# Sums of squares taken by ScalarE from rows in natural layout, latents copied out of PSUM unscaled, and the core's own tile of tokens put first, in a hybrid attention layer on eight cores

## The chip, the cores and the metric

The kernel runs on the 8 cores of one Trainium2 chip. Each core computes the output of its own 128 tokens and writes nothing that another core reads. The metric is the device time of the slowest core, in microseconds (us). Five engines of a core are spoken of: TensorE (PE, matrix products), VectorE (DVE), ScalarE (ACT), GpSimd (POOL) and SyncE (SP), whose queue issues nearly all loads.

## The reference, cut to what matters

```python
h = rms_norm(x, g_in)                     # 1024 tokens x 2048
proj = h @ w_in                           # one projection, split by columns
# a: sliding window attention, 16 heads of 64, 2 key/value heads
# b: latent attention: c = rms_norm(b_ckv) @ b_w_kv_up -> keys and values of 4 heads,
#    one rotary key of 64 columns for all heads
# m: cross attention to 256 memory tokens, mem = rms_norm(mem) @ m_w_kv
mixed = concat(out_a * silu(gate_a), out_b * silu(gate_b), out_m * silu(gate_m))
return x + mixed @ w_o
def rms_norm(x, g):
    return x * rsqrt(mean(x * x) + EPS) * g      # EPS = 1e-6, all in float32
```

A core needs the latent keys and values (branch b) of all 1024 tokens, since its tokens look back at earlier ones, but everything else only for its 128 own tokens, for 64 tokens ahead of them (the window) and for the 256 memory tokens.

## The kernel before

Every product is made as three products of a "hi" and a "lo" part in float32r. ScalarE makes the hi part (a copy), VectorE the lo part (raw minus hi), so each operand of TensorE passes ACT and then DVE.

**The latent stage** is the loop `for t in range(TT)` that every engine runs in its own copy, with TT = 8 tiles of 128 tokens. TensorE's iteration `t` is: the product of x tile `t` with `kvr` (48 matmuls of 320 columns: 256 for the latent `c`, 64 for the rotary key), with transposes in between (`turn_latent(t - 1)`, `turn_keys(t - 2)`); then `up(t - 1)`, 12 matmuls that turn the latent of the tile before into keys and values; then pieces `STEP[t]` to `STEP[t + 1]` of the weight stream `w`, 0, 4, 4, 4, 4, 5, 5 and 5 of them. These are 512 KB each and belong to the projections of the core's own tokens. After the loop the remaining pieces follow, up to 119, with the attention steps put between them at fixed piece numbers.

ACT's iteration `t` stands in this order: `high(n)` for the first pieces (up to `MID[t]`), `latent_high(t - 1)` (the hi part of the turned latent), `high(n)` for the rest, `x_high` of the next tile's first half, `latent_out(t)` (the copies of `c` and the rotary key out of PSUM), `up_out(t - 1)`, `x_high` of its second half. DVE follows in the same order with `low(n)`, `latent_low(t - 1)`, `x_low`, and the norms. TensorE's `up(t - 1)` waits for `latent_low(t - 1)`. So whatever stands ahead of `latent_high` on ACT stands ahead of `up` on TensorE.

**The factor of the norm.** `rms_norm(x)` is applied after the product, as a factor by token. Its sum of squares over 2048 columns is made by GpSimd from the transposed tile: `square` multiplies a half tile by itself, `sum_up` folds the 8 blocks of 128 columns into one, and `sum_squares` on TensorE adds over partitions with 4 (for memory 8 per half, in all 32) matmuls against two columns of ones. `token_mean` on DVE copies the sums out, `token_root` on POOL makes the factor, and `latent_out` uses it as `scale`. `latent_norm` on DVE then normalizes the latent ahead of its transpose.

**Loads.** SP issues them in one list (`load_x`, `load_kvr`, `load_w`). `w_raw` has RAW = 6 buffers: `load_w(n)` waits until piece n - 6 was used (`w_used`). `load_x` waits in the same way for `x_used`, with three buffers. The loads of one queue begin in the order of the list.

**After the latent stage** the memory tiles are gained (`gain`) and split (`mem_low`) by POOL, which then folds their squares (L526). TensorE takes the memory tokens' sums of squares after piece 53 (`T_MEM`).

Of the kernel before, what the change touches and what calls it, by code (L numbers as in the profile page):

```python
# [14 lines left out]
P = 128  # L15
# [55 lines left out]
SUMS = [("x", t, h) for t in range(3) for h in range(2)] + [("o", 0, 0), ("x", 3, 0), ("x", 3, 1), ("o", 0, 1)]  # L71
SUMS += [("x", t, h) for t in (4, 5) for h in range(2)] + [("p", 0, 0)]
SUMS += [("x", t, h) for t in (6, 7) for h in range(2)] + UNITS[-4:]
TILES = [("x", t) for t in range(5)] + [("o", 0), ("x", 5), ("p", 0), ("x", 6), ("x", 7)]
TILES += [("m", 0), ("m", 1)]
GAINED = [u for u in UNITS if u[0] != "x"]

ACT_SQUARES = [("o", 0, 0), ("o", 0, 1), ("x", 1, 0), ("x", 1, 1)] + GAINED[2:]
POOL_SQUARES = [u for u in UNITS if u not in ACT_SQUARES]
UNIT = {u: i for i, u in enumerate(UNITS)}  # L80
SUM = {u: i for i, u in enumerate(SUMS)}
TILE = {t: i for i, t in enumerate(TILES)}
XS = 6
XRAW, XHI = 3, 2
OWN, PREV, MEM0 = TT, TT + 1, TT + 2
# [15 lines left out]
T_KEYS, T_UP, T_Q, T_LAST, T_AK, T_AQ, T_MQ, T_MEM, T_KM = 31, 35, 38, 42, 50, 53, 49, 53, 67  # L101
# [3 lines left out]
ROWS = (("a_g_q", AD), ("a_g_k", AD), ("b_g_cq", BQR), ("b_g_ckv", BKVR), ("m_g_q", MD), ("invf", 32),  # L105
# [23 lines left out]
def layer(nc, io):  # L129
    with ExitStack() as ctx:  # L130
# [49 lines left out]
        rr = small("rr", [P, S_ALL])  # L180
        st = small("st", [P, 5, AH + BH + MH])
# [1607 lines left out]
```

## Time and profile before

| what | us |
|---|---|
| median of 3 runs, without the profiler | 467.93 (467.19 to 469.47) |
| profiled execution, span of the slowest core (core 3) | 489.3 |
| profiled execution, span of the fastest core (core 4) | 472.7 |
| busy in that span: PE, DVE, ACT, POOL | 419.4, 323.6, 229.8, 203.2 |
| loaded and stored by DMA | 81.4 MB, 166 GB/s over the span |

All times read from the trace are of core 3 in one profiled execution. Its span is 21.4 us above the median of the runs. The page gives no more than 0.5 us ahead of the first instruction, so the span is the profiled execution's own time. A matmul's duration depends on the clock that TensorE was granted (the column PEclk, 1.00 for 2.4 GHz, 0.50 for 1.2 GHz; a mean between them stands for a stretch of less than full speed).

### The profile page before, as it was taken

The page shows a single profiled execution, that of the slowest core. Times are in us where ns is not written, and L with a number is a line of the kernel's source. Part 1 is how long each engine was busy: PE and PEld are TensorE (multiplying, and loading weights), DVE is VectorE, ACT ScalarE, POOL GpSimd, SP SyncE. Part 2 cuts the span into 40 slices and gives each one's busy share as a digit, 9 for nine tenths or more (in the row PEclk, how much of TensorE's full clock was granted, in tenths as well). Part 3 has the DMA queues.
Part 4 walks back from the last instruction along what each step waited for, and adds up shares of the span by engine and source line. Part 5 has one row for each costly group of instructions (what it writes and reads, how often), then busy time and mean ns, then how long its engine had stood idle before and what let it go on. Part 6 is the DMA issues. An engine that isn't in the chain of part 4 may idle for free.

```text
span 489.3 us, 6249 instructions; the slowest of 8 cores (472.7 to 489.3 us)
## 1 busy us (share of the span) xinstructions
PE 419.4 (86%) x1832; PEld 342.2 (70%) x1832; DVE 323.6 (66%) x362; ACT 229.8 (47%) x339; POOL 203.2 (42%) x184
## 2 busy tenths in 40 slices
PE   0797978799479999969847899899999999889995
PEld 0786867687469989757525568868877888677673
DVE  1867795978655385698888930656466656495674
ACT  3764423335434354639801460433454666464652
POOL 2779786877788463399991000110000102020000
PEclk9875989699968888876875787688877788778889
DMA  7989727154614341897811132023454547968893
GB/s 186 305 214 302 239 68 214 44 158 164 153 43 130 129 142 74 255 284 247 245 45 43 53 121 86 1 86 129 129 173 130 168 134 225 310 213 280 289 302 144
DMA packets 22497, 81.44 MB, mean 166 GB/s; under 512 B 2752, under 2 KB 2880, under 8 KB 22208
## 3 DMA queue, kind: packets, MB, share of 16 engines
q1 hardware_dynamic: 22320, 81.02, 53.4%
q8 instruction: 16, 0.26, 0.2%
q14 instruction: 17, 0.14, 0.1%
q10 hardware_dynamic: 144, 0.02, 0.0%
HBM read 79.98 MB, written 1.05 MB: 166 GB/s over the span
## 4 chain that ended last, share of the span: by engine, by line
PE 49%; POOL 20%; DMA 10%; issue 7%; DVE 5%; ACT 3%; SPq 2%; POOLq 1%; ACTq 0%; DVEq 0%
PE ps L1338 12%; PE ps L1339 11%; PE ps L1340 11%; DMA w_raw<-in_w 7%; POOL sq L529 5%; DMA x_raw<-in_xT 3%; POOL sq L515 3%; POOL rr L544 3%; POOL xs L536 3%; PE ps L1551 2%; POOL ss L542 2%; PE ps L1525 2%; PE ps L1596 1%; PE ps L1524 1%; PE ps L1594 1%
## 5 line engine op out<-in xcount | busy, mean ns | idle before, releaser
L947 DVE TENSOR_TENSOR w_lo<-w_raw,w_hi 128x1024 fp32r<-128x1024 f32 x119 | 165.5, 1408 | 55.1 <-ACT w_hi L641 53.7
L641 ACT ACTIVATE w_hi<-w_raw 128x1024 fp32r<-128x1024 f32 x119 | 123.1, 1055 | 55.1 <-DMA w_raw<-in_w 44.4
L1338 PE MATMUL ps<-w_hi,own_hi 128*128 128x512 f32 (+1 forms) x144 | 63.4, 440 | 6.3 <-DVE w_lo L947 6.3
L542 POOL TENSOR_SCALAR ss<-ss 128x1 f32<-128x1 f32 (+6 forms) x37 | 17.4, 469 | 107.8 <-DVE ss L997 55.0
L1338 PE MATMUL ps<-kvr_hi,x_hi 128*128 128x320 f32 x128 | 46.6, 364 | 18.0 <-DVE kvr_lo L958 15.0
L1340 PE MATMUL ps<-w_lo,own_hi 128*128 128x512 f32 (+1 forms) x144 | 60.4, 419 | 0.0
L1339 PE MATMUL ps<-w_hi,own_lo 128*128 128x512 f32 (+1 forms) x144 | 60.4, 419 | 0.0
L631 POOL TENSOR_TENSOR attn<-attn,gate 128x512 f32<-128x512 f32 x4 | 7.9, 1970 | 96.7 <-DVE attn L1160 71.1
L1339 PE MATMUL ps<-kvr_hi,x_lo 128*128 128x320 f32 x128 | 44.5, 348 | 0.0
L1340 PE MATMUL ps<-kvr_lo,x_hi 128*128 128x320 f32 x128 | 44.5, 347 | 0.0
L1338 PEld LDWEIGHTS ps<-kvr_hi,x_hi 128*128 128x128 f32 x128 | 28.9, 226 | 20.4 <-issue 20.2
L1338 PEld LDWEIGHTS ps<-w_hi,own_hi 128*128 128x128 f32 x144 | 31.5, 219 | 15.4 <-issue 10.6
L1338 PE MATMUL ps<-w_hi,mem_hi 128*128 128x512 f32 x64 | 30.9, 482 | 10.2 <-DVE w_lo L947 10.2
L529 POOL TENSOR_TENSOR sq<-sq 128x512 f32<-128x512 f32 (+1 forms) x28 | 37.8, 1351 | 2.9
L544 POOL TENSOR_TENSOR rr<-ss,mhalf 128x1 f32<-128x1 f32 (+6 forms) x37 | 36.7, 992 | 5.5 <-POOL ss L542 0.2
L1340 PEld LDWEIGHTS ps<-w_lo,own_hi 128*128 128x128 f32 x144 | 31.3, 218 | 6.0
L1339 PEld LDWEIGHTS ps<-w_hi,own_lo 128*128 128x128 f32 x144 | 31.7, 220 | 4.8
L1338 PE MATMUL ps<-w_hi,mixT_hi 128*128 128x512 f32 x64 | 28.9, 452 | 5.9 <-DVE w_lo L947 5.7
L953 DVE TENSOR_TENSOR x_lo<-x_raw,x_hi 128x1024 fp32r<-128x1024 f32 x16 | 21.0, 1312 | 18.0 <-ACT x_hi L651 14.4
L1339 PE MATMUL ps<-w_hi,mem_lo 128*128 128x512 f32 x64 | 29.2, 457 | 0.0
L1339 PEld LDWEIGHTS ps<-kvr_hi,x_lo 128*128 128x128 f32 x128 | 29.0, 227 | 0.2
L515 POOL TENSOR_TENSOR sq<-x_raw 128x1024 f32<-128x1024 f32 x13 | 26.2, 2012 | 7.1 <-DMA cols<-in_cols 6.3
(254 smaller groups left out, 835.2 us busy)
## 6 DMA issues: line engine op xcount, KB each, us to landing
w_raw<-in_w SPq DMA_DIRECT2D x119, 512.0 KB, 5.0
x_raw<-in_xT SPq DMA_DIRECT2D x16, 512.0 KB, 5.1
kvr_raw<-in_w_kvr SPq DMA_DIRECT2D x4, 640.0 KB, 11.3
mem_raw<-in_memT SPq DMA_DIRECT2D x4, 512.0 KB, 8.7
own_raw<-in_xoT SPq DMA_DIRECT2D x2, 512.0 KB, 14.9
up_raw<-in_w_kv_up SPq DMA_DIRECT2D x1, 1024.0 KB, 12.5
x_nat<-in_x SPq DMA_DIRECT2D x1, 1024.0 KB, 9.9
out_y<-y SPq DMA_DIRECT2D x4, 256.0 KB, 4.1
```

Of the source, the lines that this page charges most:

```text
L515: g.tensor_tensor(squares_of(unit), flat, flat, ALU.mult).then_inc(x_squared, 1)
L529: steps.did(g.tensor_tensor(s[:, 0:n], s[:, 0:n], s[:, n:2 * n], ALU.add))
L536: g.tensor_tensor(xs[:, u % XS, 0:width], s[:, 0:n], s[:, n:2 * n], ALU.add).then_inc(xs_ready, 1)
L542: steps.did(g.tensor_scalar(ss[0:rows_, a:b], ss[0:rows_, a:b], 1.0 / width, EPS, ALU.mult, ALU.add))
L544: g.tensor_tensor(rr[0:rows_, a:b], ss[0:rows_, a:b], mhalf[0:rows_].to_broadcast([rows_, b - a]), ALU.pow).then_inc(done, 1)
L641: a.activation(w_hi[:, n % SPLIT, :], w_raw[:, n % RAW, :], ACT.Copy).then_inc(hi_ready, 1)
L947: v.tensor_tensor(w_lo[:, n % RAW, :], w_raw[:, n % RAW, :], w_hi[:, n % SPLIT, :].bitcast(F32), ALU.subtract).then_inc(lo_ready, 1)
L953: v.tensor_tensor(lo_of(unit), raw_of(unit), hi_of(unit).bitcast(F32), ALU.subtract).then_inc(x_lo_ready, 1)
L1338: mm(out, a_hi, b_hi, start=start, stop=False)
L1339: mm(out, a_lo, b_hi, start=False, stop=False)
L1340: return mm(out, a_hi, b_lo, start=False, stop=stop)
L1525: ins = mm(ps[:, 4 + half, :], qrT[0:BR, h, :], krT[0:BR, keys], start=False, stop=True)
```

## The change

1. `square`, `sum_up`, `unit_square`, `sum_squares` and `token_mean` are gone. Instead every tile is loaded a second time, as rows in natural layout (`load_natural`, two halves of 128 x 1024, `XN` = 2 buffers), and ACT squares it with a running sum per row (`natural_square`). So 8 tiles, the 64 window tokens and 2 memory tiles are loaded again, 22 loads. Their sources `x_rows`, `prev_rows` and `mem_rows` are new inputs.
2. The latent and the rotary key are copied out of PSUM with no scale. The mean square of x, times EPS, is added to that of the latent in place of EPS (`token_floor`, `latent_root`, `key_root`, `rotary_root`), which gives the same normalized value. The gain `g_ckv` goes into the weights `up_hi` and `up_lo`; `latent_norm` is gone, and the latent's factor is applied to the values (`vB`) only.
3. The order of the tiles differs by core: its own tile is tile 0, and the mask by chunk is permuted to match. The factor of its own tokens is then that of tile 0.
4. X tiles alternate between PSUM banks 2 and 3, `turn_latent` stands at k = 3 and no longer at k = 11, and squares of the memory tiles are ACT's. The own tile is still loaded a second time in transposed form (`own_raw`).

The diff, cut to its core:

```diff
+            def load_natural(i, h):
+                u = NAT[(i, h)]
+                wait(sp, xn_summed, u - XN + 1)
+                part = slice(1024 * h, 1024 * h + 1024)
...
+                sp.dma_start(to, of).then_inc(xn_loaded[u % XN], 16)
...
             sp.dma_start(up_raw[:], io["w_kv_up"]).then_inc(up_loaded, 16)
+            load_natural(0, 0)
+            load_natural(0, 1)
             load_x(2, 0)
...
                 for n in range(RAW + STEP[t], RAW + STEP[t + 1]):
                     load_w(n)
+                if t + 1 < TT:
+                    load_natural(t + 1, 0)
+                    load_natural(t + 1, 1)
+                if t == 3:
+                    load_natural(PREV, 0)
+                    load_natural(PREV, 1)
...
             for n in range(RAW + STEP[TT], NPIECE):
                 load_w(n)
+                if n - RAW in (T_UP, T_UP + 1):
+                    sp.wait_ge(aq_ms, 1)
+                    for h in range(2):
+                        load_natural(MEM0 + n - RAW - T_UP, h)
...
+            def natural_square(i, h):
+                u = NAT[(i, h)]
+                n = CHUNK if i == PREV else P
+                act.wait_ge(xn_loaded[u % XN], 16 * (u // XN + 1))
+                a.activation(xn[0:n, u % XN, :], xn[0:n, u % XN, :], ACT.Square,
+                             accum_out=sx[0:n, 2 * i + h:2 * i + h + 1]).then_inc(xn_summed, 1)
...
             def latent_out(t):
                 act.wait_ge(x_used, 2 * t + 2)
-                act.wait_ge(rs_ready, rs_count("x", t))
                 wait(act, c_turned, t - 1)
-                a.activation(c_nat[:, t % 2, :], ps[:, X_BANK(t), 0:BKVR], ACT.Copy, scale=col("x", t)).then_inc(c_kept, 1)
+                a.activation(c_nat[:, t % 2, :], ps[:, X_BANK(t), 0:BKVR], ACT.Copy).then_inc(c_kept, 1)
...
                 latent_out(t)
+                if t + 1 < TT:
+                    x_high(("x", t + 1, 1))
                 if t >= 1:
                     up_out(t - 1)
...
+                if t + 1 < TT:
+                    natural_square(t + 1, 0)
+                    natural_square(t + 1, 1)
+                if t == 3:
+                    natural_square(PREV, 0)
+                    natural_square(PREV, 1)
...
             def turn_latent(t):
-                pe.wait_ge(c_normed, t + 1)
+                pe.wait_ge(c_kept, 2 * t + 2)
...
-                if n == T_MEM:
-                    sum_squares("m", 0)
-                    sum_squares("m", 1)
```

The order on SP, before, from the first loads of `w` to those of iteration 2; `x2` is a count of equal rows:

```order
L445 DMA w_raw<-in_w 128x1024 x6
L462 DMA prev_raw<-in_xpT 128x1024
L463 DMA posi<-in_positions 128x10
L464 DMA masks<-in_masks 128x208
L437 DMA x_raw<-in_xT 128x1024 x2
L445 DMA w_raw<-in_w 128x1024 x4
L437 DMA x_raw<-in_xT 128x1024 x2
L445 DMA w_raw<-in_w 128x1024 x4
L437 DMA x_raw<-in_xT 128x1024 x2
```

And the same stretch of SP's list now (`xn` is the buffer of natural rows):

```order
L425 DMA w_raw<-in_w 128x1024 x6
L454 DMA prev_raw<-in_xpT 128x1024
L455 DMA posi<-in_positions 128x9
L456 DMA masks<-in_masks 128x208
L435 DMA xn<-in_x_rows 128x1024 x2
L417 DMA x_raw<-in_xT 128x1024 x2
L425 DMA w_raw<-in_w 128x1024 x4
L435 DMA xn<-in_x_rows 128x1024 x2
L417 DMA x_raw<-in_xT 128x1024 x2
L425 DMA w_raw<-in_w 128x1024 x4
L435 DMA xn<-in_x_rows 128x1024 x2
```

Two natural loads stand behind the last `w` load of each iteration and ahead of the x loads of the next.

ACT, before, from the end of iteration 0 into iteration 1 (`cT_hi` is `latent_high`, `up_hi` and `own_hi` are hi parts of the up weights and of the own tile):

```order
L677 ACTIVATE junk,ss<-c_nat 128x256
L651 ACTIVATE x_hi<-x_raw 128x1024
L789 ACTIVATE up_hi<-up_raw 128x2048
L651 ACTIVATE own_hi<-own_raw 128x1024 x2
L683 ACTIVATE cT_hi<-ps 128x256
L641 ACTIVATE w_hi<-w_raw 128x1024 x4
L651 ACTIVATE x_hi<-x_raw 128x1024
```

And now:

```order
L673 ACTIVATE junk,ss<-c_nat 128x256
L647 ACTIVATE x_hi<-x_raw 128x1024
L782 ACTIVATE up_hi<-up_raw,cols 128x1024 x2
L659 ACTIVATE xn,sx<-xn 128x1024 x2
L647 ACTIVATE own_hi<-own_raw 128x1024 x2
L659 ACTIVATE xn,sx<-xn 128x1024 x2
L679 ACTIVATE cT_hi<-ps 128x256
L637 ACTIVATE w_hi<-w_raw 128x1024 x4
```

The squares of tile 0 (first L659 row) and of tile 1 (second) now stand ahead of the first `cT_hi`.

ACT now at the end of iteration 3 and the start of iteration 4, where the window rows come in as well:

```order
L685 ACTIVATE k_nat<-ps 128x512
L687 ACTIVATE vB<-ps,rr 128x512
L659 ACTIVATE xn,sx<-xn 128x1024 x2
L659 ACTIVATE xn,sx<-xn 64x1024 x2
L637 ACTIVATE w_hi<-w_raw 128x1024
L679 ACTIVATE cT_hi<-ps 128x256
L637 ACTIVATE w_hi<-w_raw 128x1024 x3
```

Before, the L659 rows were not there, and the copy `x_hi` stood behind `k_nat`. Elsewhere in the loop the two squares stand in the same place, between `vB` and the next iteration's first `w_hi`.

## Rows read from the trace of the kernel before

**Rows 1.** Chain that ended last, shares by engine.
```profile
PE 49%; POOL 20%; DMA 10%; issue 7%; DVE 5%; ACT 3%; SPq 2%; POOLq 1%; ACTq 0%; DVEq 0%
```

**Rows 2.** Stretches: length, busy PE, PEld, DVE, ACT, POOL; PEclk, DMA share, GB/s.
```profile
60.00:140.00 80.00, 59.72 (x300) 52.01 (x299) 60.43 (x59) 28.12 (x47) 63.15 (x58) 0.87 0.43 125
200.00:220.00 20.00, 15.61 (x67) 12.18 (x65) 18.17 (x24) 9.14 (x13) 14.54 (x16) 0.79 0.98 292
```

**Rows 3.** PE in time: start, length, line, tiles, [idle before <- what ended it].
```profile
45.00 0.77 PE L1338 MATMUL ps<-up_hi,cT_hi 128*128 128x512 f32 x1 [1.46 <-DVE cT_lo L1008]
...
54.72 0.30 PE L1338 MATMUL ps<-kvr_hi,x_hi 128*128 128x320 f32 x1
...
123.33 0.38 PE L1338 MATMUL ps<-kvr_hi,x_hi 128*128 128x320 f32 x1 [0.96 <-ACT kr_all L675]
...
143.38 0.51 PE L1338 MATMUL ps<-up_hi,cT_hi 128*128 128x512 f32 x1
...
160.60 0.33 PE L1338 MATMUL ps<-kvr_hi,x_hi 128*128 128x320 f32 x1
...
170.27 0.43 PE L1338 MATMUL ps<-up_hi,cT_hi 128*128 128x512 f32 x1
...
181.30 0.33 PE L1338 MATMUL ps<-kvr_hi,x_hi 128*128 128x320 f32 x1
...
190.44 0.43 PE L1338 MATMUL ps<-up_hi,cT_hi 128*128 128x512 f32 x1
...
203.06 0.43 PE L1367 MATMUL ps<-ident,c_nat 128*128 128x128 f32 x2
```

**Rows 4.** Loads by window of issue: KB each, median us from issue to landing.
```profile
w_raw<-in_w SPq DMA_DIRECT2D x1, 512.0 KB, 5.6
w_raw<-in_w SPq DMA_DIRECT2D x1, 512.0 KB, 4.3
masks<-in_masks SPq DMA_DIRECT2D x1, 104.0 KB, 13.1
DMA to landing us min/median/max: 3.1/5.0/13.3
```

**Rows 5.** SP's queue in time.
```profile
35.92 0.76 SPq L464 DMA_DIRECT2D masks<-in_masks  x1
54.96 0.33 SPq L445 DMA_DIRECT2D w_raw<-in_w  x1
```

**Rows 6.** Groups by line: count, busy us, mean ns, idle before.
```profile
L641 ACT ACTIVATE w_hi<-w_raw 128x1024 fp32r<-128x1024 f32 x119 | 123.1, 1055 | 55.1 <-DMA w_raw<-in_w 44.4 <-PE ps L1340 10.7
L947 DVE TENSOR_TENSOR w_lo<-w_raw,w_hi 128x1024 fp32r<-128x1024 f32 x119 | 165.5, 1408 | 55.1 <-ACT w_hi L641 53.7 <-DVE cq L975 0.2 <-DVE sin L979 0.2
```

**Rows 7.** DVE in time, at 111 and between 252 and 269 us.
```profile
111.89 1.21 DVE L947 TENSOR_TENSOR w_lo<-w_raw,w_hi 128x1024 fp32r<-128x1024 f32 x1
...
113.16 0.41 DVE L1008 TENSOR_TENSOR cT_lo<-ps,cT_hi 128x256 fp32r<-128x256 f32 x1
...
252.30 2.28 DVE L947 TENSOR_TENSOR w_lo<-w_raw,w_hi 128x1024 fp32r<-128x1024 f32 x1
254.50 1.25 DVE L415 TENSOR_TENSOR tab_one<-cos,rows 128x32 f32<-128x32 f32 x1
...
268.56 0.18 DVE L415 TENSOR_TENSOR tab_one<-cos,rows 128x32 f32<-128x32 f32 x1
```

**Rows 8.** PE in time, between 255 and 309 us.
```profile
255.04 0.77 PE L1338 MATMUL ps<-w_hi,mem_hi 128*128 128x512 f32 x1 [6.64 <-DVE w_lo L947]
...
263.76 0.77 PE L1338 MATMUL ps<-w_hi,mem_hi 128*128 128x512 f32 x1 [3.53 <-DVE w_lo L947]
...
301.62 0.58 PE L1359 MATMUL ps<-ones,sq_mem 128*128 128x2 f32 x4
...
308.28 0.45 PE L1496 MATMUL ps<-ident,a_tmp 128*128 128x128 f32 x1 [1.29 <-DVE st L1132]
```

**Rows 9.** The stretch behind the sums of the memory tiles, columns as rows 2.
```profile
308.30:314.00 5.70, 5.70 (x26) 5.60 (x27) 4.88 (x6) 3.01 (x5) 0.76 (x3) 0.50 0.01 3
```

More of the change, by code:

```diff
@@ new lines, in token_root, with latent_root @@
+            def token_root(i, rows_=P):
+                s = slice(0, rows_)
+                col = slice(S_RS + i, S_RS + i + 1)
+                steps.did(g.tensor_scalar(ss[s, col], ss[s, col], EPS, 1.0, ALU.add, ALU.mult))
+                steps.settle()
+                g.tensor_tensor(rr[s, col], ss[s, col], mhalf[s], ALU.pow).then_inc(rs_ready, 1)
+            def latent_root(t):
+                pool.wait_ge(c_squared, t + 1)
+                c = slice(S_C + t, S_C + t + 1)
+                steps.did(g.tensor_scalar(ss[:, c], ss[:, c], 1.0 / BKVR, floor_x[:, t:t + 1], ALU.mult, ALU.add))
+                steps.settle()
+                steps.did(g.tensor_scalar(floor_c[:, t:t + 1], ss[:, c], EPS, None, ALU.mult))
+                g.tensor_tensor(rr[:, c], ss[:, c], mhalf[:], ALU.pow).then_inc(c_root, 1)
+                steps.settle()
@@ L617, in _ @@
                 mem_low(u)
-            for u in UNITS[-4:]:
-                sum_up(u)
-            token_root("m", 0)
-            token_root("m", 1)
+            for t in range(2):
+                token_floor(MEM0 + t)
+                token_root(MEM0 + t)
             root(S_KM, S_KM + 2 * MH, MD, km_ms, 1, km_root)
@@ L1240, in _ @@
                     x_low(("x", 1, 1))
-                latent_norm(t)
                 if t >= 1:
@@ L1246, in _ @@
                 if t == 0:
-                    dve.wait_ge(up_hi_ready, 1)
-                    v.tensor_tensor(up_lo[:], up_raw[:], up_hi[:].bitcast(F32), ALU.subtract).then_inc(up_lo_ready, 1)
+                    for k in range(2):
+                        dve.wait_ge(up_hi_ready, k + 1)
+                        v.scalar_tensor_tensor(out=up_lo[:, k, :], in0=up_raw[:, k, :], scalar=g_ckv[:, k:k + 1],
+                                               in1=up_hi[:, k, :].bitcast(F32), op0=ALU.mult, op1=ALU.subtract
+                                               ).then_inc(up_lo_ready, 1)
                     x_low(("o", 0, 0))
@@ L1768 @@
         chunk = 2 * c + np.arange(P) // CHUNK
-        mask_b = np.where(np.arange(NCHUNK)[None] <= chunk[:, None], 0.0, MASKED)
+        order = [c] + [t for t in range(TT) if t != c]
+        key_chunks = np.array([2 * t + i for t in order for i in range(2)])
+        mask_b = np.where(key_chunks[None] <= chunk[:, None], 0.0, MASKED)
         key_chunk = 2 * c - 1 + np.arange(KEYS_A) // CHUNK
@@ L1772 @@
         mask_a = np.where((key_chunk[None] >= 0) & (back >= 0) & (back <= 1), 0.0, MASKED)
-        p_own, p_prev = pos[own], pos[prev]
+        p_prev = pos[prev]
         mine = {
             "xoT": tile_T(x0[own]), "xpT": tile_T(x0[prev]), "x": x0[own],
-            "positions": np.concatenate([pos.reshape(TT, P).T, p_own[:, None],
+            "xT": np.stack([tile_T(x0[t * P:(t + 1) * P]) for t in order]),
+            "x_rows": x0.reshape(TT, P, D)[order], "prev_rows": x0[prev],
+            "positions": np.concatenate([pos.reshape(TT, P)[order].T,
                                          np.concatenate([p_prev, p_prev])[:, None]], 1),
```

269 lines of the change are left out of this document (89 added, 180 removed).

## The prediction

> **What bounds the kernel now.** I read the chain of waits first, by engine: GpSimd holds 20% of a chain that is otherwise TensorE's [rows 1], although POOL is idle for most of the kernel. Then the stretches: from 60 to 140 us PE is busy 59.7 of 80 us and POOL 63.2 [rows 2]. Then TensorE in order of time [rows 3]. The reader is to see the period of the latent loop. Tile 2 begins at 54.7 us and tile 5 at 123.3: 22.9 us for an iteration. Tiles 6 and 7 begin at 160.6 and 181.3, the loop ends at 203.1. So the last three take 37.3, 20.7 and 21.8 us. In the early ones PE waits for POOL's sums; in the last two it is busy throughout. Last I read the loads [rows 4, 5], since the change adds 22 of them.
>
> **What goes.** The squares and folds of POOL leave the chain. If nothing took their place, PE would set the early period. From one `up` to the next tile it needs 9.7 us (45.0 to 54.7 [rows 3]); the tile and its transposes take about as long as from 160.6 to 170.3, 9.7 us, and less at full clock. That is 19.4 us at most, not 22.9, and about 15 us fewer in iteration 5: some 25 us over the stage.
>
> **What comes in its place.** ACT reaches the squares of tile t at the end of its iteration t - 1, and everything of iteration t stands behind them: the hi parts of the next pieces and `latent_high(t - 1)`, for which `up(t - 1)` waits. The two natural loads stand in SP's list behind the iteration's last `load_w`, and that one waits until PE has used the iteration's last piece. So neither can be issued before PE begins tile t, at a time I call T. The cover of the old scheme, six buffers of `w` loaded ahead, is gone for ACT. Its chain from T:
>
> - Last `w` load issued at T + 0.3 (54.96 against 54.72 [rows 3, 5]), landing 5.6 us later; in iteration 6 it was 4.3 [rows 4].
> - Two natural loads of 524 KB queue behind it. At the 292 GB/s of a stretch with DMA 98% busy [rows 2] that is 1.8 us each, so the second has landed at T + 9.5.
> - Its square: an ACT operation of this size takes 1.06 us [rows 6]: T + 10.6.
> - One hi part 1.0, its lo part 1.2, the latent's hi and lo 0.4 each, partly overlapped, with hand-overs of 0.3 [rows 6, 7]: `up` starts at T + 13.5 with one piece ahead of it (iteration 3), T + 14.7 with two (2 and 5).
> - Iteration 4 also waits for the window rows. With two buffers their loads are not issued before the squares of tile 4 are done, and with a landing of at least 3.1 us [rows 4] and a square behind it this adds 4.2: T + 17.7.
> - Iteration 6: landing 4.3, and the hi parts of the query latent with their copies on ACT add 0.4: T + 13.8. Iteration 7: landing 5.0, the median of all [rows 4], T + 14.1.
>
> PE would be at `up` by T + 8 to T + 9.7, so it waits 4 us or more each time. From `up` on I take the rows: 9.7 us for iterations 2 to 4, 17.2, 11.0 and 12.6 for 5, 6 and 7 (143.4 to 160.6, 170.3 to 181.3, 190.4 to 203.1 [rows 3]). The 9.7 contains matmuls at the low clock after a wait; the other three were run without a wait, and for each I add 1 us for a stretch at 1.2 GHz (after such waits the profile granted 0.50 [rows 9]).
>
> The start: `masks` is issued at 35.9 and lands at 49.0 [rows 4, 5]. The loads of tile 0's rows fill a gap of the queue and shift nothing; those of tile 1 wait for ACT's first square and land behind `masks`, at 52.6. Two squares, of which one is hidden, hi and lo of the latent: the first `up` at 54.5, not 45.0. Tile 2 then begins at 64.2, 9.5 late.
>
> Sum of the loop: T(2) = 64.2. T(5) = 64.2 + 14.7 + 13.5 + 17.7 + 3 x 9.7 = 139.2. T(6) = 139.2 + 14.7 + 17.2 + 1 = 172.1. T(7) = 172.1 + 13.8 + 12.0 = 197.9. End = 197.9 + 14.1 + 13.6 = 225.6, against 203.1: **+22.5 us**. The parts are +9.5 at the start, +6.4 over iterations 2 to 4, -4.4 in 5, and +11 in 6 and 7, which had no wait to lose.
>
> The Trainium skill, "DMA: Bandwidth & Descriptors", section "Anatomy of one DMA — SWDGE (gpsimd) path", gives 2.0 us plus bytes over 436 GB/s: 3.2 us for 512 KB, which is this trace's minimum of 3.1, while the loads that count here took 4.3 to 5.6, behind others. An estimate from that page puts the second natural square 3.6 us sooner; that case is the first rival.
>
> **After the loop.** The 32 small matmuls of the memory sums go: from 301.6 to 308.3 PE did only these and waited [rows 8], 6.7 us. The next 5.7 us were granted 0.50 [rows 9]; at about 0.81 they take 3.5, another 2.2. **-8.9 us.** POOL's four folds of memory squares (252 to 258) go too. In that time DVE's `w_lo` took 2.28 and three of four small tables 1.25, where they take 1.21 and 0.18 otherwise [rows 7]: 1.1 + 3.3 = **-4.4 us**, and PE waits for exactly these (3.5 us at 263.8 [rows 8], then 1.2 for the first exponential). Bounds: 0, if another wait is right behind, and 4.7.
>
> ACT's squares of memory rows now wait for four more loads in the busiest stretch of DMA. Worked like the loop, the hi parts of pieces 42 to 46 come some 3 us late. I take 0: PE idles 6.6 us before 255.0 [rows 8] for POOL's gains and lo parts, which keep their place. If that cover is gone it costs 3.
>
> **At nothing:** GpSimd's short factor operations, at most 1 us each, finish while PE works on the next tile; the gain in `up_hi` and `up_lo` is in operations that were there (DVE's 2048 wide one becomes two of half the size); the new tile order changes addresses and no count; alternating banks and the earlier transpose only free a wait that now ends before the natural squares; `latent_norm` is off a path that ACT now sets. Each is worth between -1 and +1 us.
>
> Net: 22.5 - 8.8 - 4.4 = +9.3 us. The sum stands against a profiled span of 489.3 us, 4.6% above the runs. What it consists of is latencies and queue times, so I carry it over unscaled: 467.9 + 9.3 = **477 us**.
>
> **Rivals.**
>
> *A. The natural rows land in time (faster).* For: quiet landings of 3.1 us exist [rows 4]. Then the second square ends 3.6 us earlier in each of six iterations, 21.6 us in all, and POOL's relief wins: 455 us. Against: the last `w` of each iteration is itself in a burst of four or five, and the naturals are behind it. The forecast turns into a gain once the second natural half lands before T + 8 on average. The mechanism is the same queue behind the same last `w`; its price per iteration is the landing time.
>
> *B. DVE gets more back (no change).* Its 119 `w_lo` average 1408 ns against an undisturbed 1210 [rows 6, 7]. The Trainium skill, "SBUF — State Buffer", section "SBUF: two separate sides", has GpSimd and two-input VectorE operations lock each other out for a whole instruction; the tables at 254.5 agree (1.25 for 0.18). If 8 us of the 24 that this makes in sum lie on the path, in the start and behind the loop, the result is 469. Against: within the loop DVE only follows ACT.
>
> *C. The extra loads slow all others.* 22 loads are 11.0 MB on top of 81.4. At 1.8 us more for each iteration's landing, the loop ends 11 us later still: 488 us.
>
> *D. The change does not do what it says*, for instance if squares on ACT are so long that they take the place of the folds by themselves. ACT is busy only 28 of 80 us [rows 2] and gets 2.1 us per iteration more; this alone costs nothing, so I give it no chance of its own.
>
> **How the numbers follow.** Half a percent of the median, 2.3 us, is about what a measurement of this kernel can tell from no change. The serial loop (477, or 488 as in C) has 0.66, of which C has 0.12; A has 0.22; B has 0.12. So faster 0.22, same 0.12, slower 0.66. The range is 458 to 490: it reaches to A's value, whose full 3.6 us per iteration are unlikely, and past C. The likeliest case alone would be 470 to 484.
>
> **What would show it.** Right: ACT idle before the first square of each pair, ended by the DMA of `xn`, some 7 to 12 us; PE idle before `up` 4 to 6 us in every iteration, ended by `cT_lo`; the first `up` near 54 us, the end of the loop near 225, a longer wait in iteration 4; no POOL in the chain; no matmuls with two columns near 300. Wrong: `up` follows its tile at once, or the loop ends before 203. If the loop ends later but the time is lower, the part behind 203 us was worth more than 13 us.

## The result and the profile after

The changed kernel takes **501.8 us** in the median (496.6 to 504.6, 4 runs), against 468.7 us for the kernel before on the same chip. The ratio is 1.067 (95% interval 1.061 to 1.074), so 7% slower. On a second chip it was 1.077 (1.071 to 1.083). In some executions one half of the chip's cores is granted a lower clock than the other; the ratios and the times of the table below leave these out, and for e6, e7 and e8, whose chip had no others for the kernel before, they are of the slowest of cores 0 to 3. I had forecast 477 us in a range of 458 to 490: the sign was right, the size was not.

The page of the profile after. First the chain by engine, then groups (line, engine, operation, tiles, count | busy us, mean ns | idle before, releaser), then loads (count, KB each, median us to landing):

```profile
PE 45%; DMA 28%; issue 9%; DVE 7%; ACT 6%; POOL 2%; SPq 1%; POOLq 1%; ACTq 0%; DVEq 0%
...
L659 ACT ACTIVATE xn<-xn 128x1024 f32<-128x1024 f32 (+1 forms) x22 | 23.2, 1055 | 102.9 <-DMA xn<-in_x_rows 92.0
L1314 PE MATMUL ps<-up_hi,cT_hi 128*128 128x512 f32 x32 | 19.1, 597 | 58.0 <-DVE cT_lo L990 58.0
...
w_raw<-in_w SPq DMA_DIRECT2D x119, 512.0 KB, 5.3
...
xn<-in_x_rows SPq DMA_DIRECT2D x16, 512.0 KB, 7.5
```

POOL held 20% of the chain before [rows 1] and holds 2% now; DMA went from 10% to 28%. The 22 squares are busy for 23.2 us in all, but ScalarE (ACT) idles 102.9 us ahead of them, and TensorE (PE) idles 58.0 us ahead of `up`. These two idle times are one chain. Here is ACT's list from the end of iteration 3 of the latent loop into iteration 4 (start, length, line, tiles, [idle before <- what ended it]; short operations between these are left out):

```profile
109.53 0.68 ACT L687 ACTIVATE vB<-ps,rr 128x512 f32<-128x512 f32 x1
121.72 1.06 ACT L659 ACTIVATE xn<-xn 128x1024 f32<-128x1024 f32 x1 [11.51 <-DMA xn<-in_x_rows]
123.00 1.06 ACT L659 ACTIVATE xn<-xn 128x1024 f32<-128x1024 f32 x1
126.62 1.06 ACT L659 ACTIVATE xn<-xn 64x1024 f32<-64x1024 f32 x1 [2.47 <-DMA xn<-in_prev_rows]
129.94 1.06 ACT L659 ACTIVATE xn<-xn 64x1024 f32<-64x1024 f32 x1 [2.17 <-DMA xn<-in_prev_rows]
131.00 1.04 ACT L637 ACTIVATE w_hi<-w_raw 128x1024 fp32r<-128x1024 f32 x1
```

The last work of iteration 3 ends at 110.2. Then ACT stands still until the rows of tile 4 land, and twice more for the window rows. Only at 131.0 does it make the next hi part. That one is of piece 12, whose load was issued an iteration earlier; the four loads of `w` issued from 110.4 on are for pieces 14 to 17. PE in order of time, rows picked, the answer to [rows 3]:

```profile
55.84 0.77 PE L1314 MATMUL ps<-up_hi,cT_hi 128*128 128x512 f32 x1 [20.91 <-DVE cT_lo L990]
66.46 0.30 PE L1314 MATMUL ps<-kvr_hi,x_hi 128*128 128x320 f32 x1
80.47 0.76 PE L1314 MATMUL ps<-up_hi,cT_hi 128*128 128x512 f32 x1 [6.16 <-DVE cT_lo L990]
103.56 0.77 PE L1314 MATMUL ps<-up_hi,cT_hi 128*128 128x512 f32 x1 [5.00 <-DVE cT_lo L990]
114.20 0.30 PE L1314 MATMUL ps<-kvr_hi,x_hi 128*128 128x320 f32 x1
134.06 0.77 PE L1314 MATMUL ps<-up_hi,cT_hi 128*128 128x512 f32 x1 [12.02 <-DVE cT_lo L990]
160.19 0.77 PE L1314 MATMUL ps<-up_hi,cT_hi 128*128 128x512 f32 x1 [7.51 <-DVE cT_lo L990]
191.38 0.87 PE L1331 MATMUL ps<-ident,k_nat 128*128 128x128 f32 x3 [8.23 <-DVE cqT_lo L1017]
220.16 0.77 PE L1314 MATMUL ps<-up_hi,cT_hi 128*128 128x512 f32 x1 [6.38 <-DVE cT_lo L990]
233.38 0.38 PE L1322 MATMUL ps<-ident,c_nat 128*128 128x128 f32 x2
```

The first `up` is at 55.8, every later one but that of iteration 6 waits 5 to 12 us, iteration 4 longest, and the loop ends at 233.4. In iteration 6 the wait stands not ahead of `up` but inside tile 6, ahead of the transposes of the keys, and is ended by `cqT_lo`, the lo part of the query latent.

### The profile page after: what moved, and what is told of

The parts are those of the page before. It is cut to its first block, busy times and chain, and to the rows that moved or that the text cites. A ratio compares the mean times of both kernels' runs of the same rounds, so it can differ in the third digit from the quotient of the medians.

```text
span 495.0 us, 5969 instructions; the slowest of 8 cores (479.3 to 495.0 us)
## 1 busy us (share of the span) xinstructions
PE 374.8 (76%) x1762; PEld 300.7 (61%) x1762; DVE 279.0 (56%) x343; ACT 243.4 (49%) x375; POOL 103.0 (21%) x123
## 4 chain that ended last, share of the span: by engine, by line
PE 45%; DMA 28%; issue 9%; DVE 7%; ACT 6%; POOL 2%; SPq 1%; POOLq 1%; ACTq 0%; DVEq 0%
DMA xn<-in_x_rows 16%; PE ps L1314 12%; PE ps L1315 11%; PE ps L1316 11%; DMA w_raw<-in_w 10%; ACT w_hi L637 4%; DVE w_lo L946 3%; PE ps L1479 2%; PE ps L1478 2%; PE ps L1505 1%; POOL mem_raw L513 1%; PE ps L1550 1%; DMA cols<-in_cols 1%; PE ps L1548 1%; DMA xn<-in_prev_rows 1%
## 5 line engine op out<-in xcount | busy, mean ns | idle before, releaser
L946 DVE TENSOR_TENSOR w_lo<-w_raw,w_hi 128x1024 fp32r<-128x1024 f32 x119 | 149.9, 1282 | 117.2 <-ACT w_hi L637 115.3
L659 ACT ACTIVATE xn<-xn 128x1024 f32<-128x1024 f32 (+1 forms) x22 | 23.2, 1055 | 102.9 <-DMA xn<-in_x_rows 92.0
L1314 PE MATMUL ps<-w_hi,own_hi 128*128 128x512 f32 (+1 forms) x144 | 59.1, 411 | 18.6 <-DVE w_lo L946 18.5
L1314 PE MATMUL ps<-up_hi,cT_hi 128*128 128x512 f32 x32 | 19.1, 597 | 58.0 <-DVE cT_lo L990 58.0
L1315 PE MATMUL ps<-w_hi,own_lo 128*128 128x512 f32 (+1 forms) x144 | 56.6, 393 | 0.0
L1316 PE MATMUL ps<-w_lo,own_hi 128*128 128x512 f32 (+1 forms) x144 | 56.3, 391 | 0.0
L1314 PE MATMUL ps<-kvr_hi,x_hi 128*128 128x320 f32 x128 | 44.1, 344 | 14.5 <-DVE kvr_lo L956 14.5
L1314 PEld LDWEIGHTS ps<-up_hi,cT_hi 128*128 128x128 f32 x32 | 9.3, 292 | 61.4 <-issue 59.4
L1314 PE MATMUL ps<-w_hi,mem_hi 128*128 128x512 f32 x64 | 27.4, 428 | 4.0 <-DVE w_lo L946 4.0
L527 POOL TENSOR_SCALAR ss<-sx 128x1 f32<-128x1 f32 (+1 forms) x11 | 4.4, 398 | 108.0 <-ACT xn L659 108.0
L1316 PEld LDWEIGHTS ps<-kvr_lo,x_hi 128*128 128x128 f32 x128 | 26.4, 206 | 0.0
## 6 DMA issues: line engine op xcount, KB each, us to landing
kvr_raw<-in_w_kvr SPq DMA_DIRECT2D x4, 640.0 KB, 10.1
```

Source lines behind the costliest of these rows:

```text
L659: a.activation(xn[0:n, u % XN, :], xn[0:n, u % XN, :], ACT.Square, accum_out=sx[0:n, 2 * i + h:2 * i + h + 1]).then_inc(xn_summed, 1)
L946: v.tensor_tensor(w_lo[:, n % RAW, :], w_raw[:, n % RAW, :], w_hi[:, n % SPLIT, :].bitcast(F32), ALU.subtract).then_inc(lo_ready, 1)
L1314: mm(out, a_hi, b_hi, start=start, stop=False)
L1315: mm(out, a_lo, b_hi, start=False, stop=False)
L1316: return mm(out, a_hi, b_lo, start=False, stop=stop)
```

## The experiments

All are edits of the changed kernel, except e5, which is the kernel before once more. Each run is compared with the kernel before on the chip that it ran on:

| run | edit | us | ratio to before |
|---|---|---|---|
| changed | | 500.7 | 1.067 |
| e1, e11 | squares one tile later | 438.9, 439.5 | 0.933, 0.936 |
| e2 | row loads ahead of `w` | 444.2 | 0.944 |
| e3 | squares, no row loads | 426.3 | 0.907 |
| e4 | row loads, nobody waits | 436.2 | 0.928 |
| e6 | window rows apart | 500.3 (cores 0 to 3) | 1.074 |
| e7 | query latent first | 498.4 (cores 0 to 3) | 1.070 |
| e10 | as e7 | 503.6 | 1.073 |
| e9 | changed, second chip | 506.4 | 1.077 |
| e8 | all loads and squares re-placed | 430.4 (cores 0 to 3) | 0.924 |
| e12 | as e8, squares behind the latent's copy, memory loads spread | 454.2 | 0.970 |
| e14 | as e1 | 435.5 | - |
| e15 | as e8 | 436.4 | - |
| e16 | as e8, one copy ahead of the squares | 430.5 | - |

The intervals of the ratios are 0.002 to 0.007 to either side; those of cores 0 to 3 have none. Over all cores e6, e7 and e8 have medians of 507.0, 506.6 and 443.1 us. On the chip of e13 to e16 the kernel before took 479 to 498 us, at mean clocks from 0.79 to 0.88. Its ratios say nothing, and I compare those four with each other only.

**Wait, traffic or ScalarE's time (e1 to e4).** e1:

```
-                if t + 1 < TT:
-                    natural_square(t + 1, 0)
-                    natural_square(t + 1, 1)
+                natural_square(t, 0)
+                natural_square(t, 1)
```

with the factors on GpSimd moved to match, and `xp`, two buffers for the window rows in space that is not yet used. (The window rows are squared an iteration later too.)

> The changed kernel, but ScalarE squares the rows of tile t at the end of iteration t and no longer at the end of iteration t - 1, so nothing for up(t - 1) stands behind them; the window rows get buffers of their own. All loads stay. Theory (the serial chain last w load, natural loads, squares, hi parts, cT_hi, up): the waits of TensorE ahead of up, 6.2, 5.0, 12.0, 7.5 and 6.4 us in the changed kernel, and the 20.9 us ahead of the first up shrink to 3 us or less each, the loop ends near 190 us, and the kernel takes 455 to 465 us against 502. Rival 1 (22 more loads slow the others): the loop still ends after 215 and the time stays over 485. Rival 2 (the squares' own time on ScalarE): the same work stands in the same engine's list, so little changes, over 490.

e2 keeps the squares where they are and moves the loads:

```
                 for n in range(RAW + STEP[t], RAW + STEP[t + 1]):
                     load_w(n)
-                if t + 1 < TT:
-                    load_natural(t + 1, 0)
-                    load_natural(t + 1, 1)
```

(the last three lines stand ahead of the `for` instead; the window rows have buffers of their own here too).

> The changed kernel with the squares where it has them; only the loads of the next tile's natural rows are issued ahead of the iteration's w loads instead of behind them, and the window rows have buffers of their own, loaded an iteration earlier. Theory: the squares find their rows from tile 2 on, the five waits of 5 to 12 us ahead of up go, the first one (20.9 us, rows of tile 1 behind the masks) stays, and the time is 466 to 475. Rival 1 (traffic): not under 485, since the bytes are the same. Rival 2 (ScalarE's squares are too long): not under 490.

In e3 and e4 the squares read a resident weight, `a.activation(xq[0:n], kvr_hi[0:n, 0:4, 0:256].bitcast(F32), ACT.Square, ...)`. e3 has no row loads in the loop, e4 has them all, and in its loop the sync engine waits only until the load before into the same buffer has landed, for no square.

> The changed kernel without the 18 loads of natural rows of the tiles and the window: ScalarE squares as many elements at the same place, read from a resident weight, so the sums of squares of the tokens are not those of the reference (those of the memory rows are). Neither the wait nor the traffic is there, the squares' time is. Theory: as e1 without the traffic, 452 to 462. Rival 2 (the squares' own time): over 490. Rival 1 and the theory are told apart by the next run.

> As e3 (squares of a resident weight at the same place, sums of squares not the reference's), but all natural rows are loaded at their old place in the list and nobody waits for them before the loop is over. Traffic without the wait. Theory: within 5 us of e3. Rival 1 (contention of the added 9 MB): 25 us or more above e3, near 490.

ScalarE's squares by themselves cost nothing that matters: e3 has all of them and is the fastest. The traffic costs 9.9 us, give or take 3 (e4 against e3). The wait costs the rest (ACT's for the rows and, with it, the sync engine's for the squares): the changed kernel and e4 issue the same loads at the same places and do the same squares, and stand at 1.067 and 0.928, **some 65 us apart**. Two independent cures, the squares later or the loads earlier, each bring back nearly all of it. Both also give the window rows their own buffers; e6, below, shows that this by itself brings nothing. The groups of ACT's squares and of PE's `up`, from 40 to 235 us, first of the changed kernel, then of e1:

```profile
L659 ACT ACTIVATE xn<-xn 128x1024 f32<-128x1024 f32 (+1 forms) x16 | 16.9, 1057 | 97.0 <-DMA xn<-in_x_rows 91.5 <-DMA xn<-in_prev_rows 4.6
L1314 PE MATMUL ps<-up_hi,cT_hi 128*128 128x512 f32 x28 | 17.6, 627 | 58.0 <-DVE cT_lo L990 58.0
```

```profile
L666 ACT ACTIVATE xn<-xn 128x1024 f32<-128x1024 f32 x18 | 18.9, 1058 | 8.0 <-DMA xn<-in_mem_rows 8.0
L1320 PE MATMUL ps<-up_hi,cT_hi 128*128 128x512 f32 x31 | 13.3, 429 | 4.7 <-DVE cT_lo L996 4.7
```

ACT's 97 us of idle time become 8, all of them for the memory rows and so behind the loop. PE's 58 become 4.7, and 3.4 more ahead of e1's first `up`, which at 38.97 lies just outside the stretch. The rows land no faster in e1 (medians of 7.1 to 9.2 us by core, against 7.4 to 9.5), and nobody notices. The time, 438.9 us, was 16 to 26 us better than my theory of e1 had it, and the rows point to a part of it: `up`'s matmuls take 429 ns each, not 627. A wait is paid twice. The stretch from 60 to 140 us (busy us and instructions of PE, PEld, DVE, ACT, POOL; PEclk, DMA share, GB/s), of the changed kernel and of e4:

```profile
60.00:140.00 80.00, 56.81 (x277) 49.66 (x276) 35.14 (x49) 36.64 (x66) 18.07 (x28) 0.82 0.48 165
```

```profile
60.00:140.00 80.00, 74.29 (x443) 68.12 (x444) 51.60 (x66) 53.74 (x91) 23.80 (x39) 0.97 0.73 232
```

PE is granted 0.82 on average where it stops before each `up`, and 0.97 where it does not. The mean matmul takes 56.81 / 277 = 205 ns in the one and 168 in the other, but that compares different mixes: e4's stretch holds 96 short matmuls of 256 columns that the other has not reached. By shape (mean ns behind the busy us), the changed kernel and then e4:

```profile
L1314 PE MATMUL ps<-up_hi,cT_hi 128*128 128x512 f32 x13 | 8.5, 653 | 23.2 <-DVE cT_lo L990 23.2
L1314 PE MATMUL ps<-kvr_hi,x_hi 128*128 128x320 f32 x48 | 15.3, 319 | 0.0
```

```profile
L1328 PE MATMUL ps<-up_hi,cT_hi 128*128 128x512 f32 x16 | 6.4, 400 | 2.3 <-DVE cT_lo L1004 2.3
L1328 PE MATMUL ps<-kvr_hi,x_hi 128*128 128x320 f32 x65 | 21.7, 334 | 7.5 <-DVE x_lo L965 7.5
```

Only `up` is slower: 590 to 653 ns against 391 to 400 over its three kinds. The products with `kvr` are not (309 to 319 ns against 319 to 334), nor are those of `w` with the own tile (390 in both). The `up` behind the wait at 103.56 runs at 0.50, which is 1.2 GHz:

```profile
103.50:108.00 4.50, 4.44 (x11) 3.55 (x12) 4.50 (x5) 3.57 (x7) 1.45 (x2) 0.50 0.00 0
```

At the high clock this takes half as long, so a wait costs some 2 us more than its own length (my estimate from this row). How the 65 us split into standing still and slower matmuls over the whole kernel no run here isolates.

**The execution that my rows came from (e5).**

> The kernel before, unchanged, profiled once more. The rows of my sum come from an execution of 489.3 us, in which TensorE was granted 0.80 of full speed from 315 to 420 us; the timed runs lie 20 us lower. If the sum was carried over from an execution unlike the timed ones, this profile has a span of 463 to 469 us, a granted clock over 0.95 in the stretch where TensorE does not wait (88 us of work where there were 105), and a loop that ends near 195 to 203 us; the changed kernel's profile is then 25 to 33 us longer, spread over loop and rest as the spans say. If the execution was like any other, the span is 485 or more again and the difference between the medians is still to be explained.

On cores 4 to 7 of this chip the clock was lower (0.84 to 0.86 over the span), so I take core 1 (span 466.0, mean clock 0.912) as the partner of the changed kernel's core 2 (495.0, 0.886). The two stretches in which PE is busy throughout, first as in the execution I had (columns as above), then here:

```profile
140.00:203.00 63.00, 63.00 (x344) 58.51 (x343) 38.12 (x40) 30.86 (x56) 35.39 (x42) 0.80 0.39 124
315.00:420.00 105.00, 105.00 (x467) 83.57 (x466) 63.21 (x87) 53.03 (x96) 7.50 (x5) 0.80 0.47 148
```

```profile
140.00:203.00 63.00, 60.62 (x366) 54.56 (x364) 43.88 (x47) 35.89 (x62) 40.47 (x46) 0.98 0.50 151
315.00:420.00 105.00, 99.27 (x502) 79.36 (x502) 72.99 (x96) 60.53 (x103) 9.63 (x6) 0.97 0.62 201
```

```profile
195.43 0.38 PE L1367 MATMUL ps<-ident,c_nat 128*128 128x128 f32 x2
```

The loop of the kernel before ends at 195.4 here; in [rows 3] it was 203.1. My rows came from an execution at 0.80. In the runs of 469 to 471 us on two other chips every core has a mean clock of 0.90 to 0.94 over the span; core 3 of my execution had 0.80. Against this partner the changed kernel's loop ends 38.0 us later (233.4 - 195.4), and what is behind the loop takes 261.6 us against 270.6, 9.0 less. The sum is +29.0, the difference of the spans. Other cores say the same: the loop ends between 225.2 and 237.0 us on the eight cores of the changed kernel, median 232.4, and between 194.2 and 196.2 on cores 0 to 3 of e5.

**The window rows (e6) and the query latent (e7, e10).**

> The changed kernel with one edit: the two halves of the window rows are loaded into buffers of their own, so that they no longer wait for the squares of tile 4 and nothing else waits for them. My sum had 4.2 us for that wait in iteration 4 (T to up: 12.0 us of waiting there against 5.0 in the one before). Theory: the wait ahead of up(3) falls from 12.0 to 6 to 8 us, and the time by 4 to 7 us, to 495 to 498. Rival (the wait only moves, the next loads arrive no earlier): the time stays within 2 us of 502.

```profile
127.45 1.06 ACT L666 ACTIVATE xn<-xn 128x1024 f32<-128x1024 f32 x1 [14.94 <-DMA xn<-in_x_rows]
130.82 1.06 ACT L666 ACTIVATE xn<-xn 128x1024 f32<-128x1024 f32 x1 [2.23 <-DMA xn<-in_x_rows]
133.51 1.06 ACT L661 ACTIVATE xp<-xp 64x1024 f32<-64x1024 f32 x1 [1.54 <-DMA xp<-in_prev_rows]
```

This is ACT ahead of iteration 4 on core 0 of e6. The rival was right: nothing is gained. The window rows are now in flight together with the rows of tile 4, and ACT has to wait for the second half of those as well, 0.8 to 2.2 us on all eight cores, which it does on no core of the changed kernel or of e9. The wait ahead of `up` is 9.6 to 14.4 us over the cores, where it was 10.1 to 14.1, and 9.8 to 13.0 in e9. The ratios, 1.074 here and 1.070 in e7, are no lower than e9's, 1.068 on cores 0 to 3. A buffer more only changes which transfer one waits for.

```
-                if t == 6:
-                    cq_high()
...
+                if t == 5:
+                    cq_high()
                 if t + 1 < TT:
                     natural_square(t + 1, 0)
```

(and `cq_low` on VectorE in the same way).

> The changed kernel with one edit: in iteration 6 ScalarE and VectorE make the hi and lo parts of the query latent ahead of the squares of tile 6, not behind them, because the transposes of the keys inside tile 6 wait for those parts. I had 0.4 us for this; the profile of the changed kernel shows TensorE waiting 8.2 us inside tile 6. Theory: that wait goes, up(5) waits 5 us instead, and the time falls by 4 to 6 us to 496 to 498. Rival (up(5) waits for the same squares anyway, so the wait only changes its place): within 2 us of 502.

> The changed kernel, unchanged, so that the next three have a partner on their own chip. Both theories: 1.060 to 1.074 times the kernel before, and TensorE waits 4 us or more ahead of nearly every up.

> The kernel of e7 once more (hi and lo parts of the query latent ahead of the squares of tile 6), beside the changed kernel on the same chip. In the trace of e7 iteration 6 took 5.6 us less from T to up than in the changed kernel, but its time stood to the kernel before as the changed kernel's does, on another chip. Theory: 4 to 6 us under e9. Rival (what is won in iteration 6 is a wait elsewhere): within 2 us of e9.

Beside the changed kernel on one chip (e9: 506.4 us, e10: 503.6) the gain is 2.9 us, under the theory's 4 to 6, over the rival's 2, and within the spread of either (502.0 to 508.4 and 501.3 to 506.3). PE at the start of tile 6 and where it waits next, on core 1 of e9 and of e10:

```profile
184.43 0.30 PE L1314 MATMUL ps<-kvr_hi,x_hi 128*128 128x320 f32 x1
...
201.86 0.39 PE L1314 MATMUL ps<-up_hi,cT_hi 128*128 128x512 f32 x1
```

```profile
183.10 0.30 PE L1313 MATMUL ps<-kvr_hi,x_hi 128*128 128x320 f32 x1
...
197.23 0.77 PE L1313 MATMUL ps<-up_hi,cT_hi 128*128 128x512 f32 x1 [5.84 <-DVE cT_lo L990]
```

From T, the time at which PE begins the tile, to `up` e10 takes 14.1 us and e9 17.4; over all cores it is 13.0 to 14.5 against 17.0 to 18.6. But `up` waits 5.8 us now for the same squares, and tile 7 takes 15.4 from T to `up` instead of 14.2. The loop ends 1.7 us earlier on this core, and over the cores no earlier at all (medians of 236.2 against 233.9). So the wait changed its place, as the rival has it, and a small gain is neither shown nor ruled out.

**Behind the loop (e13).** `load_natural` of the memory rows is left out, and the four squares read `own_hi`.

> The changed kernel without the four loads of memory rows: ScalarE squares as many elements of a resident tile at the same places, so the memory tokens' sums of squares are not the reference's. The sync engine is no longer held behind the squares of the window queries. I had expected 4.4 us from GpSimd's missing folds in the stretch from the query transposes to those of the memory queries; the changed kernel took 52.5 us for it and the kernel before, at the same granted clock, 52.7. Theory (the gain is there and the four loads with their hold eat it): the stretch falls to 46 to 49 us and the time by 3 to 7 us. Rival (TensorE is behind GpSimd's gains and lo parts in this stretch, so folds and loads both cost nothing): the stretch stays at 51 to 53 us and the time within 2 us of the changed kernel's 1.067 to 1.077 times the kernel before.

Its times, 502.5 to 512.8 us, say nothing on this chip, but the stretch can be compared. It took 50.0 to 50.4 us on cores 0 to 5. In the changed kernel it is 49.5 to 55.2 over the cores, median 50.3 (core 2, which I had read, has 52.5), and in e9 49.8 to 55.9, median 50.8. In the kernel before it is 52.7 to 53.0 on cores 0 to 3 of e5. So the four loads and their hold cost nothing that shows, as the rival has it, but the missing folds do give some 2.5 us, not the 4.4 of my sum and not nothing. What binds here, in POOL's, DVE's and PE's list of e13, core 1:

```profile
269.31 6.67 POOL L566 TENSOR_TENSOR mem_lo<-mem_raw,mem_hi 128x1024 fp32r<-128x1024 f32 x2
276.06 0.19 POOL L513 TENSOR_SCALAR ss<-ss 128x4 f32<-128x4 f32 x1
276.40 1.01 POOL L515 TENSOR_TENSOR rr<-ss,mhalf 128x4 f32<-128x4 f32 x1
277.51 2.76 DVE L1081 TENSOR_TENSOR mq<-mq,rr 128x512 f32<-128x512 f32 x1 [3.75 <-POOL rr L515]
282.94 1.21 DVE L947 TENSOR_TENSOR w_lo<-w_raw,w_hi 128x1024 fp32r<-128x1024 f32 x1
284.62 0.77 PE L1315 MATMUL ps<-w_hi,mem_hi 128*128 128x512 f32 x1 [6.81 <-DVE w_lo L947]
```

The factors of the memory queries stand in POOL's list behind two lo parts of the memory tiles. DVE waits 3.75 us for them, multiplies twice while POOL makes the next two lo parts, and only then makes the `w_lo` for which PE waits 6.8 us. The kernel before has the same (core 1 of e5):

```profile
242.53 2.76 DVE L1098 TENSOR_TENSOR mq<-mq,rr 128x512 f32<-128x512 f32 x1 [3.74 <-POOL rr L544]
247.96 2.28 DVE L947 TENSOR_TENSOR w_lo<-w_raw,w_hi 128x1024 fp32r<-128x1024 f32 x1
250.70 0.76 PE L1338 MATMUL ps<-w_hi,mem_hi 128*128 128x512 f32 x1 [7.88 <-DVE w_lo L947]
```

Of the folds' price the 1.1 us on this `w_lo` (2.28 against 1.21) lies ahead of PE's wait, the small tables behind it. The Trainium skill, "SBUF — State Buffer", section "SBUF: two separate sides", has GpSimd and a VectorE operation with two SBUF inputs hold their shared port for a whole instruction; these traces agree, with 2.28 us for a `w_lo` beside POOL's fold, which starts at 247.45, and 1.21 alone. What binds the stretch, as I read these rows, is the same lock and the order of POOL's list around work that neither kernel drops; no run changes that order.

**Better places (e8, e12, e14 to e16).** e8 re-places everything that the edit brought in:

```
+                if t >= 1:
+                    load_natural(t, 0)
+                    load_natural(t, 1)
                 for n in range(RAW + STEP[t], RAW + STEP[t + 1]):
                     load_w(n)
+                if t == 2:
...
+                if t >= 1:
+                    natural_square(t - 1, 0)
+                    natural_square(t - 1, 1)
                 latent_out(t)
```

> All loads and squares of the changed kernel, better placed: tile t is squared in iteration t + 1, ahead of the latent's copy, and its rows are loaded ahead of the iteration's w loads; at the start the masks, the window rows and the rows of tile 0 stand behind the loads that tiles 0 to 2 need; the memory rows go to four buffers of their own, loaded one between two w loads and squared ten pieces later. Theory: what 9.9 us the added traffic still cost (e4 against e3) sits at the start, where e1 waits 6.9 us for x_lo in tile 2, and in the memory stage, where the sync engine is blocked until the squares of the window queries are summed. Then 426 to 436 us, against 440 for e1. Rival (bandwidth itself: the bytes cost the same wherever they are): 438 to 444.

On cores 0 to 3 its ratio is 0.924, and that of e1, read in the same way, 0.929. On core 0 its PE waited 4.3 us in tile 2 for ACT's copy of the latent, behind the squares of tile 0 (0.3 to 3.9 on the others), and 7.2 us behind the loop for `w`. The row of the first:

```profile
52.05 0.31 PE L1355 MATMUL ps<-ident,c_nat 128*128 128x128 f32 x1 [4.31 <-ACT kr_all L698]
```

e12 goes after both:

> The kernel of e8 with three edits. In e8 TensorE waited 4.3 us in tile 2 for the copy of the latent, which stood behind the squares of tile 0 and their late rows: the squares now stand behind that copy. The four loads of the memory tiles were in one block ahead of six w loads, for which TensorE waited 7.2 us: they now stand one between two w loads. Of GpSimd's gains of the memory tiles one stands ahead of the last keys' factors, and the memory rows are loaded and squared two pieces later. Theory: these waits shrink and nothing takes their place: 428 to 434 us where e11 has 440, 0.90 to 0.92 of the kernel before. Rival (bandwidth and the clock bind by now): within 4 us of e11.

> The kernel of e1 once more (squares of tile t at the end of iteration t, window rows apart), beside the next one on the same chip. 0.927 to 0.940 times the kernel before.

e11 took 439.5 us and e12 454.2: 15 us worse, and neither the theory (428 to 434) nor the rival (within 4 us). In e8 the squares stood ahead of the latent's copy and of `up_out`; in e12 they stand between the two. There they also come behind the hi part of the next x tile, so later, and the loads with them: the sync engine can issue no rows before the squares of the tile before are done. On core 1 the latent of tile 4 is copied at 97.1 us in e12 and at 97.4 in e8, but the next rows are issued at 104.8 and not at 96.5, and the next `w` at 106.3 and not at 98.6. Tile 6 begins at 135.4 to 142.1 us, in e8 at 124.6 to 131.2 (cores 0 to 3); up to there the place of the squares is all that differs. What the other two edits did behind it no run separates. The 7.2 us behind the loop, which e11 has as well (6.8 to 7.2), became 8.9, and a new wait of 2.8 to 6.3 us came out on all cores in front of the query latent's products, here on core 1:

```profile
176.53 0.55 PE L1349 MATMUL ps<-w_hi,cqT_hi 128*128 128x256 f32 x1 [6.27 <-ACT aq L734]
```

Last, three versions side by side:

> The kernel of e1 a third time, as the partner of the next two on their chip: 0.927 to 0.940 times the kernel before.

> The kernel of e8 once more (squares ahead of the latent's copy one iteration later, rows loaded ahead of the w loads, masks and window rows later, memory rows in buffers of their own). Its cores that ran at the clock of e1's took 424 to 429 us against 426 to 440. Theory: 4 to 8 us under e14 on the same chip. Rival (the difference was the chip's): within 2 us.

> The kernel of e8 with one edit: in iteration 1 alone the latent's copy stands ahead of the squares of tile 0, for which TensorE waited 4.3 us in tile 2. In e12, where this was so in every iteration, ahead of up_out, the copies of key and value waited for the squares' loads, and the kernel lost 15 us. Theory: 2 to 4 us under e15. Rival (tile 2 waits for its own rows then, which land at 51 us): within 1 us of e15.

They took 435.5, 436.4 and 430.5 us. Between e14 and e15 the rival holds: no difference. e16, from two executions, is 5 to 6 us under both, more than its theory had and more than its rival (the median of all four is 435.3). So the better places are worth some 1% at most, which two executions do not establish. Most of the traffic's some 10 us seems to stay, though e3 was not run on this chip. The version to keep is e1, the simplest: **0.933 and 0.936 of the kernel before**, on two chips.

## Why the prediction was right in sign and wrong in size

Against e5's core 1 the spans differ by 29.0 us, and I had 9.3 (the net has 8.8 where its terms, 6.7 and 2.2, give 8.9). The 19.7 us between are three of its steps. The medians differ by 33 us; the last 4 I take for spread of cores and runs (the changed kernel's cores lie between 479 and 495 us in one execution), which no run isolates.

- **"So I carry it over unscaled": this step failed, 7.6 us.** I subtracted a loop end of 203.1 from a sum that is mostly latencies. The 203.1 came from an execution granted 0.80, and its iterations 5 to 7 are TensorE at work; of my own sum only the parts behind `up` in those iterations came from there. In e5, at 0.98 over this stretch, the loop ends at 195.4. I had seen that the span was 4.6% above the runs and argued it away.
- **The sum of the loop, 7.8 us short** (225.6 forecast, 233.4 measured). The mechanism held in every iteration: ACT idle ahead of the squares, ended by the DMA of `xn`; then hi parts, `cT_hi`, `cT_lo`, `up`. The first `up` came at 55.8 (54.5), tile 2 at 66.5 (64.2): 2.3. From T to `up` I had 14.7, 13.5, 17.7, 14.7, 13.8 and 14.1 us; the trace has 14.0, 12.9, 19.9, 15.4, 18.4 and 14.2: 6.3, of which 4.6 in iteration 6. There the **0.4 us for the hi parts of the query latent** were mis-sized: I costed the operation and missed who waits for it, the key transposes in the middle of tile 6, so the rest of the tile came after the squares as well. Taking this away alone (e10) gained 2.9 us, within the spread, as the next wait took its place. The parts behind `up` were right, 72.9 us forecast and 72.2 measured.
- **After the loop, 4.2 us short** (-13.2 forecast, -9.0 measured). From the memory queries' transposes at 273.7 to the first window scores at 324.2 the kernel before needs 50.5 us; the changed one needs 43.0, from 311.4 to 354.4. That is the missing products with ones and their low clock: 7.5 of 8.8, and the same 43.0 on all cores of the changed kernel. Of the **"-4.4 us" of DVE** core 2 shows 0.2 (52.5 us against 52.7 for the stretch ahead of it), the median core 2.5 (50.3), and e13, with the four loads gone too, no more than that. This term was mis-sized by 2 us or more. The rest of the 9.0, 1.3 us on core 2, lies outside these two stretches.
- **The start** was right as a time and wrong as a price. With the wait gone the first `up` is at 42.0 in e4, 13 us before e2, which keeps it; but in e4 the second half of tile 2 then waits for its own rows, and `up(1)` is at 68.2 and 73.4. Some 5 of the 13 us stay.
- **What the wait costs in all** stands nowhere in my sum, since I took the difference to the old loop. From its terms it is 25 us of ceiling and 22.5 of loss, 47.5; measured 65. I had put TensorE's own period at "19.4 us at most". Without waits it is 15.9 (e4, `up` at 84.14 and 100.02), at a granted clock of 0.97 over the stretch.
- **Rivals.** A was the place to look: e1 and e2 are A, reached by moving either end of the wait, and it gives 439 and 444, not 455. B is not borne out: the 119 `w_lo` take 149.9 us in the changed kernel instead of 165.5 [rows 6], but only the 2.5 us above are seen in the time. C has its price right for another kernel: 9.9 us of traffic for my 11, seen only where nothing waits (e3, e4). D was rightly given nothing. The prediction's sentence from the Trainium skill, "DMA: Bandwidth & Descriptors", section "Anatomy of one DMA — SWDGE (gpsimd) path", gave an estimate of 3.2 us for such a load; that section is on loads that GpSimd issues and these are the sync engine's, and behind a burst of `w` the medians by core were 7.4 to 9.5.

## What to carry to other kernels

Work that is taken from a slow engine and given to an idle one brings its own loads. Ask of each in-order list what stands behind it: here 1 us squares, needed an iteration later, stood ahead of hi parts that were needed at once, and turned a gain of 7% into a loss of 7%. Place such work as late as its result allows and its loads as early as their buffer allows; one of the two is enough. And check that the profiled execution of the kernel before has the clock of its timed runs, before a difference is taken against it.

## What the runs showed of the hardware that I had not expected

- The same program is granted 0.80 in one execution and 0.97 in another, on another chip, over a stretch in which TensorE hardly stops (315 to 420 us: 467 recorded matmuls at 0.80; 502 of them in 99 busy us at 0.97). In the profiled execution of the changed kernel all eight cores were granted 0.97 to 1.00 over these 105 us; its 0.82 from 60 to 140 us has another cause, the stops.
- A second pair of loads in flight slowed the first: with the window rows issued at once, the second half of tile 4's rows was squared 10.1 to 13.7 us after the two loads began to be issued (eight cores of e6, median 11.7; core 0: issued at 117.1, squared from 130.8), against 7.7 to 10.2 in the changed kernel and in e9 (medians of 8.2 and 8.5).
